# The decay rows of a Mamba scan made by two short products a step in place of eight full-precision ones

## The chip, the cores and the metric

The program runs on one core of a Trainium2 chip. Its time is the device time of one launch in microseconds (us); lower is better. Before the change three runs took 888.22, 882.91 and 885.21 us, median 885.21.

## The reference

Two transformer-like blocks over 256 tokens of width 1024, in float32. The first has two kinds of attention and a mixture of 32 experts; it is not touched. The second begins with a Mamba-2 mixer, and the change lies in its chunked scan. There are 32 heads in 4 groups of 8, a state of 128, a head width of 64, and two chunks of 128 tokens. With dtA = dt * A and acum its running sum inside a chunk, the scan computes for each head h:

```python
# decay[l, s] = exp(acum[l] - acum[s]) for s <= l, else 0
y_intra = einsum('blsgh,bsghp->blghp', cb[..., None] * decay, xdt)
y_inter = einsum('blgn,bghpn->blghp', C_k, state) * exp(acum)[..., None]
```

Here cb is C B^T of the group and xdt is x * dt. So for each head a 128 x 128 matrix exp(acum[l] - acum[s]) is wanted, with l along one axis and s along the other. After it come the gate z, a norm by group, the output projection, an embedding step, a stick-breaking attention and a last embedding step.

## The kernel before

Everything is one program with one instruction stream for each engine, in an order written out by hand; engines wait for each other by counting semaphores, each written as wait_ge(semaphore, count). Nothing is planned by a scheduler.

Large products are made from float32 weights split in a high part (ScalarE copies it, function hi, L625) and a low part (VectorE subtracts, function lo, L1057). `product` (L1581 to L1583) then runs three single-pass matmuls of 128 x 512 for each of 4 row tiles and each of 2 token tiles: 24 for one unit of weights. Weights come in units of 1 MB over SyncE's queue into a ring of slots (L577).

The convolution stage of the mixer is a loop over ci = 0 to 5. TensorE makes 96 matmuls of 128 x 256 in each (L1853 to L1855), ScalarE takes them out (L785), VectorE does the taps (conv, L1386) and then splits two more units (L1057). TensorE starts round ci only when the convolution of round ci-2 is done and the low parts of its own two units are ready. After ci = 1, TensorE makes the running sums: for each chunk one matmul with the triangle of ones (L1864), and one for the total (L1865), into bank 5. VectorE copies them to `acum` (L1395) and forms `toend` (L1396), after which it signals acum_ready. `acum` has tokens in the partitions and heads in the columns.

Then TensorE makes the first two units of the gate z (product for AT_Z), waits for z_ready, acum_ready and cb_ready (L1879 to L1881), and enters the scan. ScalarE meanwhile applies silu to z (L778), loads another function table and takes the exponentials of `toend` (L802) and of acum (L803); the latter signals decay_ready. GpSimd waits for that signal (L1002) before its first scan step.

The scan has eight steps k, one for each chunk c and group g. TensorE's order is step_in(0), then for k = 0 to 7: step_in(k+1), a product of z (only k = 0 to 5), step_out(k).

- step_in(k): four transposes of x into bank k % 2 (L1890), then the decay rows of 8 heads into banks 2 and 3 (L1897). For each head the stationary operand is one column of dtA broadcast over 128 columns and the moving one the triangle of ones, so that each partition receives the running sum along its row. Each full-precision matmul is two records in the trace, 16 a step. Before it refills bank 2 + b, TensorE waits until VectorE has taken the step before out of it (seg_ready).
- ScalarE copies x out (L821). VectorE makes xdt (L1423), then for each head subtracts acum and adds the mask (L1429, eight instructions, four for each bank). ScalarE takes exp of each half (L826), GpSimd multiplies by cb (L1012).
- step_out(k): one matmul for the state (L1912, in the second chunk L1914) and eight of 64 columns (L1917). ScalarE copies the state (L816) in the first chunk; VectorE adds up y (L1408, in the second chunk L1410, L1411, L1413).
- The products for k = 2 and k = 4 write banks 6 and 7, which ScalarE must first have emptied by the silu of z (L778) of the unit pair before. ScalarE reaches it behind the state copy of the step before and a table load.

After the eight steps GpSimd multiplies y by z (L954), and the norms and the transposes of y (L1942) lead to the output projection.

Of the kernel before, what the change touches and what calls it, by code (L numbers as in the profile page):

```python
# [70 lines left out]
    return out  # L71


CONSTS = ["ident", "tri_le", "tri_lt", "flip", "sufneg", "negones", "ones", "segmask", "strictmask", "fold", "iota", "iota_low", "passes", "neghalf"]


def constants():

    a, b = np.arange(P)[:, None], np.arange(P)[None, :]
    parts = {  # L80
        "ident": a == b, "tri_le": a <= b, "tri_lt": a < b, "flip": a + b == P - 1,
        "sufneg": -1.0 * (a >= b), "negones": -np.ones((P, P)), "ones": np.ones((P, P)),
        "segmask": np.where(a <= b, 0.0, NEG),
        "strictmask": np.where(a < b, 0.0, NEG),
        "fold": (a % SLOTS) == np.arange(SLOTS)[None, :],
        "iota": np.broadcast_to(np.arange(32.0), (P, 32)),
        "iota_low": np.broadcast_to(np.arange(32.0) - 99.0, (P, 32)),
        "passes": np.broadcast_to(SLOTS * np.arange(8.0), (P, 8)),
        "neghalf": np.full((P, 8), -0.5),
    }  # L90
    at, col = {}, 0
    for name in CONSTS:
        at[name] = (col, parts[name].shape[1])
        col += parts[name].shape[1]
    return np.concatenate([np.asarray(parts[n], np.float32) for n in CONSTS], 1), at


def two_blocks(nc, d, out):
# [4 lines left out]
    with ctx:  # L103
# [63 lines left out]
                    v = v.rearrange("p (a b c) -> p a b c", a=dims[0], b=dims[1])  # L167
                return v

        def over(ap, *dims):  # L170

            n = ap.shape[1]
            return ap.unsqueeze(2).to_broadcast([P, n, dims[0]])

        def repeat(ap, n):

            return ap.unsqueeze(1).to_broadcast([P, n, ap.shape[1]])

        def cols(ap, n):
            return ap.rearrange("p (a b) -> p a b", a=n)  # L180
# [74 lines left out]
        acum, toend, ea = B(TT, SSM_HEADS), B(SSM_HEADS), B(SSM_HEADS)  # L255
        negA = B(SSM_HEADS)
        ssy, rsy = B(8), B(8)
        state = hn[:, :, :].rearrange("p a b -> p (a b)")
        yT, yT_lo = xc[:, 0:16, :], xc_r[:, 0:16, :]
        yT_hi = z_r.rearrange("p a b -> p (a b)").rearrange("p (a b) -> p a b", a=16)  # L260
# [687 lines left out]
        def _(pool):  # L948
# [43 lines left out]
            norm(1)  # L992
            norm(2)

            for k in range(8):
                c, g = k // 4, k % 4
                y = ym[:, c, 512 * g:512 * g + 512]
                pool.wait_ge(xt_ready, k + 1)
                if k == 0:
                    pool.wait_ge(small_loaded, 16 * SMALL_LOADS)  # L1000
                    pool.wait_ge(cb_ready, 2)
                    pool.wait_ge(decay_ready, 1)  # L1002
                if c == 0:
                    pool.wait_ge(xdt_ready, k + 1)
                    if k >= 1:
                        pool.wait_ge(intra_ps, k)
                    pool.tensor_tensor(cols(xdte, 8), cols(xdt[:, k % 2, :], 8),
                                       over(toend[:, 8 * g:8 * g + 8], HD), ALU.mult).then_inc(xdte_ready, 1)
                for b in range(2):
                    pool.wait_ge(dec_ready, 2 * k + b + 1)  # L1010
                    v = cols(seg[:, k % 2, 512 * b:512 * b + 512], 4)
                    pool.tensor_tensor(v, v, repeat(cb[:, c, P * g:P * g + P], 4), ALU.mult).then_inc(m_ready, 1)  # L1012
                pool.tensor_tensor(cols(y, 8), cols(y, 8), over(headp[:, 2, 8 * g:8 * g + 8], HD), ALU.mult)\
                    .then_inc(xd_ready, 1)
                for j in {2: [0], 3: [1], 5: [2], 6: [3], 7: [4, 5]}.get(k, []):
                    y_z(j)
# [10 lines left out]
        def _(dve):  # L1027
            chain = [0]

            def link(ins):  # L1030

                chain[0] += 1
                ins.then_inc(dve_step, 1)
                dve.wait_ge(dve_step, chain[0])
# [358 lines left out]
            conv(1)  # L1393
            dve.wait_ge(cum_ps, 1)
            link(dve.tensor_copy(acum, cols(banks[5][:, 0:64], 2)))  # L1395
            dve.tensor_tensor(toend, banks[5][:, 64:96], acum[:, 0, :], ALU.subtract).then_inc(acum_ready, 1)  # L1396
            for ci in range(2, 6):
                conv(ci)
# [145 lines left out]
        def _(pe):  # L1544
# [298 lines left out]
            for ci in range(6):  # L1843
# [15 lines left out]
                if ci == 1:  # L1859

                    pe.wait_ge(dtA_ready, 1)
                    b = banks[5]
                    for c in range(TT):
                        pe.matmul(b[:, 32 * c:32 * c + 32], C("tri_le"), dtA[:, c, :], start=True, stop=True)  # L1864
                    pe.matmul(b[:, 64:96], C("ones"), dtA[:, 0, :], start=True, stop=True).then_inc(cum_ps, 1)  # L1865

            pe.wait_ge(xc_ready, 2)
# [11 lines left out]
            pe.wait_ge(z_ready, 2)  # L1879
            pe.wait_ge(acum_ready, 1)  # L1880
            pe.wait_ge(cb_ready, 2)  # L1881

            def step_in(k):

# [7 lines left out]
                for b in range(2):  # L1892
                    if k >= 1:
                        pe.wait_ge(seg_ready, 2 * k - 1 + b)
                    for i in range(4):
                        h = 8 * g + 4 * b + i
                        ins = pe.matmul(banks[2 + b][:, P * i:P * i + P], dtA[:, c, h:h + 1].to_broadcast([P, P]),  # L1897
                                        C("tri_le"), start=True, stop=True)
                    ins.then_inc(rows_ps, 1)

            def step_out(k):
                c, g = k // 4, k % 4
# [208 lines left out]
```

## Time and profile before

| | us |
|---|---|
| median of 3 runs (882.91 to 888.22) | 885.21 |
| the profiled execution | 882.68 |
| its span in the profile | 880.9 |
| TensorE busy | 784.1 |
| VectorE busy | 430.0 |
| ScalarE busy | 340.4 |
| GpSimd busy | 101.6 |
| mean granted TensorE clock | 0.935 of full |

Busy times are unions of records, and the records of matmuls overlap; a busy TensorE is not one at its peak. What a matmul costs in a dense stretch is the distance from its start to the next one's, which is what the chain of waits lists for it. The granted clock is 1.00 (2.4 GHz) or 0.50 (1.2 GHz) at each moment, and a figure between them is the mean over a stretch that holds both.

### The profile page before, as it was taken

The page shows a single profiled execution, that of the slowest core. Times are in us where ns is not written, and L with a number is a line of the kernel's source. Part 1 is how long each engine was busy: PE and PEld are TensorE (multiplying, and loading weights), DVE is VectorE, ACT ScalarE, POOL GpSimd, SP SyncE. Part 2 cuts the span into 40 slices and gives each one's busy share as a digit, 9 for nine tenths or more (in the row PEclk, how much of TensorE's full clock was granted, in tenths as well). Part 3 has the DMA queues.
Part 4 walks back from the last instruction along what each step waited for, and adds up shares of the span by engine and source line. Part 5 has one row for each costly group of instructions (what it writes and reads, how often), then busy time and mean ns, then how long its engine had stood idle before and what let it go on. Part 6 is the DMA issues. An engine that isn't in the chain of part 4 may idle for free.

```text
span 880.9 us, 11877 instructions
## 1 busy us (share of the span) xinstructions
PE 784.1 (89%) x4806; PEld 597.6 (68%) x4806; DVE 430.0 (49%) x722; ACT 340.4 (39%) x511; POOL 101.6 (12%) x118
## 2 busy tenths in 40 slices
PE   3899998989998678768999899779998999898997
PEld 2688667865654234328999788668876887676775
DVE  2657355461111110147777555856549645455462
ACT  3555234211000000034656556425446445746331
POOL 0032110000000000010000266530000404000000
PEclk9999769999999897898999999869999999897999
DMA  8786601979999999991555333105553555111201
GB/s 308 217 285 257 268 0 48 424 294 393 421 404 420 420 420 421 413 387 73 192 192 191 115 104 102 65 1 203 190 162 127 189 191 191 49 48 48 88 9 48
DMA packets 66552, 184.50 MB, mean 209 GB/s; under 512 B 10580, under 2 KB 12866, under 8 KB 55234
## 3 DMA queue, kind: packets, MB, share of 16 engines
q1 hardware_dynamic: 65934, 183.39, 55.3%
q8 instruction: 38, 0.62, 0.3%
q10 hardware_dynamic: 564, 0.36, 0.1%
q14 instruction: 16, 0.13, 0.1%
HBM read 182.67 MB, written 1.07 MB: 209 GB/s over the span
## 4 chain that ended last, share of the span: by engine, by line
PE 70%; DMA 10%; DVE 9%; ACT 5%; POOL 3%; issue 2%; SPq 2%; DVEq 0%; POOLq 0%; ACTq 0%
PE bank L1581 10%; PE bank L1583 10%; PE bank L1582 10%; PE bank L1758 4%; DMA ring<-in_w_gate 3%; DMA x_residual<-in_w_down 3%; DMA arena<-in_w_down 3%; PE bank L1853 3%; PE bank L1854 3%; PE bank L1855 3%; PE bank L1660 3%; PE bank L1732 3%; PE bank L1800 2%; PE bank L1769 2%; DVE ring_r L1057 2%; PE bank L2021 2%
## 5 line engine op out<-in xcount | busy, mean ns | idle before, releaser
L1057 DVE TENSOR_TENSOR ring_r<-ring,ring_r 128x2048 fp32r<-128x2048 f32 x72 | 165.8, 2321 | 43.9 <-ACT ring_r L625 43.7
L1581 PE MATMUL bank<-ring_r 128*128 128x512 f32 x352 | 142.7, 405 | 11.4 <-DVE hT_r L1066 6.8
L625 ACT ACTIVATE ring_r<-ring 128x2048 fp32r<-128x2048 f32 x72 | 136.7, 1914 | 41.8 <-PE bank L1583 35.9
L1583 PE MATMUL bank<-ring_r,hT_r 128*128 128x512 f32 x352 | 138.9, 395 | 0.0
L1582 PE MATMUL bank<-ring_r 128*128 128x512 f32 x352 | 138.7, 394 | 0.0
L1581 PEld LDWEIGHTS bank<-ring_r 128*128 128x128 f32 x352 | 67.3, 191 | 27.5 <-issue 8.8
L1583 PEld LDWEIGHTS bank<-ring_r,hT_r 128*128 128x128 f32 x352 | 67.1, 191 | 14.6
L1582 PEld LDWEIGHTS bank<-ring_r 128*128 128x128 f32 x352 | 67.4, 192 | 13.7 <-issue 0.5
L1758 PE MATMUL bank<-ring,arena 128*32 128x256 f32 x640 | 66.1, 398 | 8.0 <-DMA ring<-in_w_gate 8.0
L1308 DVE TENSOR_TENSOR wr<-bank,wr 128x256 f32<-128x256 f32 x8 | 3.4, 425 | 132.8 <-ACT wr L746 132.8
L1758 PE MATMUL bank<-arena 128*32 128x256 f32 x384 | 54.4, 431 | 8.3 <-DMA arena<-in_w_gate 8.3
L972 POOL TENSOR_TENSOR rs<-ss 128x2 f32<-128x2 f32 x6 | 3.2, 528 | 460.4 <-ACT hn L616 460.4
L1853 PE MATMUL bank<-ring_r 128*128 128x256 f32 x192 | 54.9, 286 | 0.1
L1854 PE MATMUL bank<-hT_r,ring_r 128*128 128x256 f32 x192 | 54.6, 284 | 0.0
L1855 PE MATMUL bank<-ring_r 128*128 128x256 f32 x192 | 54.6, 284 | 0.0
L1758 PEld LDWEIGHTS bank<-ring,arena 128*32 128x32 f32 x640 | 32.1, 114 | 31.5 <-DMA ring<-in_w_gate 11.6
L1581 PE MATMUL bank<-ring_r,arena_r 128*128 128x512 f32 x96 | 38.6, 402 | 0.8 <-DVE arena_r L1347 0.8
L744 ACT ACTIVATE arena<-bank 128x256 f32<-128x256 f32 x8 | 3.1, 384 | 92.5 <-PE bank L1778 92.5
L1582 PE MATMUL bank<-ring_r,arena_r 128*128 128x512 f32 x96 | 38.1, 397 | 0.0
L1583 PE MATMUL bank<-ring_r,arena_r 128*128 128x512 f32 x96 | 38.0, 396 | 0.0
L1853 PEld LDWEIGHTS bank<-ring_r 128*128 128x128 f32 x192 | 37.2, 194 | 0.3 <-issue 0.2
L1758 PEld LDWEIGHTS bank<-arena 128*32 128x32 f32 x384 | 24.0, 123 | 19.7 <-DMA arena<-in_w_gate 10.6
(289 smaller groups left out, 1401.4 us busy)
## 6 DMA issues: line engine op xcount, KB each, us to landing
ring<-in_w_up SPq DMA_DIRECT2D x28, 1024.0 KB, 23.9
arena<-in_w_gate SPq DMA_DIRECT2D x20, 1024.0 KB, 21.4
ring<-in_m_in SPq DMA_DIRECT2D x20, 1024.0 KB, 7.6
arena<-in_w_down SPq DMA_DIRECT2D x16, 1024.0 KB, 22.5
ring<-in_w_in SPq DMA_DIRECT2D x12, 1024.0 KB, 7.6
ring<-in_w_gate SPq DMA_DIRECT2D x12, 1024.0 KB, 15.2
ring<-in_m_out SPq DMA_DIRECT2D x8, 1024.0 KB, 5.0
ring<-in_ple_gate SPq DMA_DIRECT2D x8, 1024.0 KB, 4.9
```

The lines of the kernel that those rows point to most:

```text
L625: act.activation(w_hi(h, of), ring[:, of.slot(of.split[h]), :], ACT.Copy).then_inc(w_hi_ready, 1)
L1057: dve.tensor_tensor(ring_r[:, slot, :], ring[:, slot, :], w_hi(h, of).bitcast(F32), ALU.subtract)\
L1581: pe.matmul(banks[bank0 + t][:, :], a, wh[:, k, :], start=kt == 0, stop=False)
L1582: pe.matmul(banks[bank0 + t][:, :], a, wl[:, k, :], start=False, stop=False)
L1583: ins = pe.matmul(banks[bank0 + t][:, :], b, wh[:, k, :], start=False, stop=kt == n_kt - 1)
L1660: pe.matmul(bank[:, lo:hi], qT_a[r0:r0 + HD, pair, P * t:P * t + P], kT_a[r0:r0 + HD, pair, 0:n], start=True, stop=False)
L1732: ins = pe.matmul(banks[4 + b][:, P * k:P * k + P], hn[:, t, P * kt:P * kt + P], sel[:, q % 2, t, :], start=t == 0, stop=t == 1)
L1758: ins = pe.matmul(banks[6 + q % 2][SLOTS * e:SLOTS * e + SLOTS, HIDDEN * i:HIDDEN * i + HIDDEN], xg[:, kt, SLOTS * e:SLOTS * e + SLOTS], c ...
L1769: ins = pe.matmul(banks[2 * t + half][:, :], selwT_q[:, P * t:P * t + P], dn[:, 512 * half:512 * half + 512], start=False, stop=False, ski ...
L1853: pe.matmul(bank, wh, hT_hi[:, kt, :], start=kt == 0, stop=False)
L1854: pe.matmul(bank, wh, hT_lo[:, kt, :], start=False, stop=False)
L1855: ins = pe.matmul(bank, wl, hT_hi[:, kt, :], start=False, stop=kt == KT - 1)
```

## The change

The decay rows no longer come from dtA at each step. Once, after the running sums, TensorE makes the sums a second time turned: heads in the partitions, tokens in the columns, in two copies (partitions 0 to 31 and 32 to 63), by four matmuls with a stationary operand of 32 columns. VectorE copies them to SBUF (`rowT`). GpSimd rounds them to the high part, replaces the second copy by the low part, and multiplies by a mask of heads so that `rowD` holds, for each chunk, 8 blocks of 128 columns, block j with only the rows of the heads that are j in their group. A small table `pick_r` has ones in the rows of the group's heads. In a step one product of 64 rows by 512 columns then fills a bank with the rows of four heads, high and low part added by the contraction. TensorE waits for decay_ready to reach 2 before the scan, and so does GpSimd. That semaphore is counted up once by GpSimd behind the new work and once by ScalarE at L803.

```diff
-CONSTS = [..., "fold", ...]
+CONSTS = [..., "headmask", "groupmask", ...]
-        "fold": (a % SLOTS) == np.arange(SLOTS)[None, :],
+        "headmask": (a % PER_GROUP) == np.arange(8)[None, :],
+        "groupmask": (a % SSM_HEADS) // 8 == np.arange(4)[None, :],
...
-        def over(ap, *dims):
+        def over(ap, *dims, rows=P):
...
-            return ap.unsqueeze(2).to_broadcast([P, n, dims[0]])
+            return ap.unsqueeze(2).to_broadcast([rows, n, dims[0]])
...
+        rowT, rowT_r = B.twin(TT, P)
+        _, split_r = B.twin(TT, P)
+        _, rowD = B.twin(TT, 8, P)
+        _, pick_r = B.twin(4)
...
# GpSimd, behind norm(2)
+            pool.wait_ge(acum_ready, 1)
+            pool.tensor_copy(pick_r[0:64, :], C("groupmask")[0:64, :])
+            link(pool.tensor_copy(split_r[0:64, :, :], rowT[0:64, :, :]))
+            link(pool.tensor_tensor(split_r[32:64, :, :], rowT[32:64, :, :], split_r[32:64, :, :].bitcast(F32),
+                                    ALU.subtract))
+            for c in range(TT):
+                ins = pool.tensor_tensor(rowD[0:64, c, :, :], repeat(split_r[0:64, c, :].bitcast(F32), 8, 64),
+                                         over(C("headmask")[0:64, :], P, rows=64), ALU.mult)
+            ins.then_inc(decay_ready, 1)
...
-                    pool.wait_ge(decay_ready, 1)
+                    pool.wait_ge(decay_ready, 2)
...
# VectorE
             link(dve.tensor_copy(acum, cols(banks[5][:, 0:64], 2)))
+            dve.tensor_copy(rowT[0:64, :, :], cols(banks[5][0:64, 128:384], 2))
...
# TensorE, behind ci = 1
                         pe.matmul(b[:, 32 * c:32 * c + 32], C("tri_le"), dtA[:, c, :], start=True, stop=True)
+                    for c in range(TT):
+                        for r0 in (0, 32):
+                            pe.matmul(b[r0:r0 + 32, 128 + P * c:256 + P * c], dtA[:, c, :], C("tri_le"),
+                                      start=True, stop=True)
...
# TensorE, before step_in(0)
             pe.wait_ge(cb_ready, 2)
+            pe.wait_ge(decay_ready, 2)
...
# TensorE, step_in
-                    for i in range(4):
-                        h = 8 * g + 4 * b + i
-                        ins = pe.matmul(banks[2 + b][:, P * i:P * i + P], dtA[:, c, h:h + 1].to_broadcast([P, P]),
-                                        C("tri_le"), start=True, stop=True)
-                    ins.then_inc(rows_ps, 1)
+                    pe.matmul(banks[2 + b][:, :], pick_r[0:64, g:g + 1].to_broadcast([64, P]),
+                              rowD[0:64, c, 4 * b:4 * b + 4, :].rearrange("p a b -> p (a b)"),
+                              start=True, stop=True).then_inc(rows_ps, 1)
```

## Rows read from the trace of the kernel before

**Rows 1.** The page: busy time of TensorE, and the chain's shares by engine.
```profile
PE 784.1 (89%) x4806; PEld 597.6 (68%) x4806; DVE 430.0 (49%) x722; ACT 340.4 (39%) x511; POOL 101.6 (12%) x118
PE 70%; DMA 10%; DVE 9%; ACT 5%; POOL 3%; issue 2%; SPq 2%; DVEq 0%; POOLq 0%; ACTq 0%
```

**Rows 2.** Groups of instructions by form, TensorE: busy us and mean ns | idle before.
```profile
L1897 PE MATMUL bank<-consts,arena 128*128 128x128 f32 x128 | 15.8, 277 | 1.2 <-DVE arena L1429 1.2
```

**Rows 3.** The chain of waits, 491 to 509 us: start, share in us, what.
```profile
491.85 1.28 ACT L802
...
493.40 0.23 ACT arena L803
493.63 0.49 ACT arena L821
...
494.91 1.04 DVE arena L1429 x4
496.00 2.19 PE bank L1897 x16
...
506.71 1.79 PE bank L1897 x16
...
508.73 0.23 PE bank L1582
```

**Rows 4.** The chain of waits, 517 to 565 us.
```profile
518.52 1.09 ACT arena L778 x2
...
562.46 0.50 ACT arena L821
...
564.30 0.68 DVE arena L1423
```

**Rows 5.** The timeline, TensorE in the scan: start, us, line, [idle before <-releaser].
```profile
491.93 0.63 PE L1890 MATMUL bank<-consts,arena 128*128 128x128 f32 x4 [1.22 <-issue]
...
519.66 0.50 PE L1581 MATMUL bank<-ring_r 128*128 128x512 f32 x1 [0.85 <-ACT arena L778]
...
562.44 1.10 PE L1914 MATMUL bank<-hn,arena 128*128 128x512 f32 x2 [0.20 <-DVE arena L1413]
```

**Rows 6.** The timeline, ScalarE and GpSimd in the scan.
```profile
496.69 2.53 POOL L1012 TENSOR_TENSOR arena<-arena 128x512 f32<-128x512 f32 x2 [0.56 <-ACT arena L826]
...
517.75 4.61 POOL L1012 TENSOR_TENSOR arena<-arena 128x512 f32<-128x512 f32 x2
...
555.99 0.63 ACT L826 ACTIVATE arena<-arena 128x512 f32<-128x512 f32 x1 [5.21 <-DVE arena L1429]
```

**Rows 7.** The chain of waits in the convolution stage.
```profile
430.55 0.36 PE bank L1864 x4
...
454.31 0.36 PE bank L1853
```

**Rows 8.** The timeline, VectorE in the convolution stage.
```profile
441.89 0.22 DVE L1395 COPY arena<-bank 128x64 f32<-128x64 f32 x1
...
449.68 4.49 DVE L1057 TENSOR_TENSOR ring_r<-ring,ring_r 128x2048 fp32r<-128x2048 f32 x2
```

**Rows 9.** The timeline, TensorE in the experts: matmuls with 32 stationary columns.
```profile
250.06 0.39 PE L1758 MATMUL bank<-arena 128*32 128x256 f32 x3
...
250.28 0.39 PE L1758 MATMUL bank<-arena 128*32 128x256 f32 x3
```

**Rows 10.** The chain of waits, stick-breaking attention: 384 columns on 128 rows, 256 on 64.
```profile
776.00 0.65 PE bank L2047 x2
...
777.26 0.63 PE bank L2036 x2
```

**Rows 11.** Stretches: us, busy of PE, PEld, DVE, ACT, POOL, granted clock, DMA share, GB/s.
```profile
494.00:496.00 2.00, 0.78 (x8) 0.54 (x7) 1.78 (x6) 0.14 (x2) 0.92 (x1) 1.00 0.61 230
568.00:570.00 2.00, 0.00 (x0) 0.00 (x0) 1.97 (x3) 0.33 (x2) 2.00 (x3) 0.52 0.00 0
588.00:590.00 2.00, 2.00 (x9) 1.65 (x8) 0.68 (x2) 0.00 (x0) 0.00 (x0) 0.86 0.00 0
```

More of the change, by code:

```diff
@@ L71, in bucket_onehot @@
     return out
-CONSTS = ["ident", "tri_le", "tri_lt", "flip", "sufneg", "negones", "ones", "segmask", "strictmask", "fold", "iota", "iota_low", "passes", "neghalf"]
+CONSTS = ["ident", "tri_le", "tri_lt", "flip", "sufneg", "negones", "ones", "segmask", "strictmask", "headmask", "groupmask", "iota", "iota_low", "passes", "neghalf"]
 def constants():
@@ L168, in view, with repeat @@
                 return v
-        def over(ap, *dims):
+        def over(ap, *dims, rows=P):
             n = ap.shape[1]
-            return ap.unsqueeze(2).to_broadcast([P, n, dims[0]])
-        def repeat(ap, n):
-            return ap.unsqueeze(1).to_broadcast([P, n, ap.shape[1]])
+            return ap.unsqueeze(2).to_broadcast([rows, n, dims[0]])
+        def repeat(ap, n, rows=P):
+            return ap.unsqueeze(1).to_broadcast([rows, n, ap.shape[1]])
         def cols(ap, n):
```

## The prediction

> **What bounds the kernel now.** I read the page first, then the chain of waits through the second block, then the timelines of the stages that the change touches, and last the granted clock by stretches. TensorE is busy for 784 of 881 us and holds 70% of the chain [rows 1]. The replaced instructions are 128 records, 15.8 us in all [rows 2]; that is the most that could go by the diff's words.
>
> The chain says where they lie on the path. In the scan a step's 16 records take 1.79 us (at 506.71, [rows 3]), next to matmuls of `product` at 0.23 us each. But the scan is not TensorE's alone. Its start hangs on ScalarE and VectorE: silu of z, table load, two small exponentials, the copy of x, four subtractions, and only then the second step's rows, at 496.00 [rows 3]. The products behind steps 2 and 4 wait for ScalarE's silu: TensorE sat idle 0.85 us for it at 519.66 [rows 5], and the same again at 541.37, since ScalarE can begin it (518.52, [rows 4]) only behind the step_out before. The end of the scan hangs on VectorE and GpSimd.
>
> **The change, part by part.**
>
> *One step's rows on TensorE.* Out: 1.79 us [rows 3]. In: two single-pass matmuls of 512 columns, 2 x 0.23 = 0.46 (508.73, [rows 3]). That they have 64 rows does not shorten them: in the attention 256 full-precision columns on 64 rows take no less a column than 384 on 128 rows. There the 128-row pair takes 0.65, so 256 columns should take 2/3 of it, 0.43, and the pair that enters the 64-row form shows 0.63, 0.20 more [rows 10]. I add 0.2 for entering. Leaving also meets a change from full to single precision, which the step before has too, so I add nothing more. A step loses 1.79 - 0.46 - 0.2 = 1.1 us. Bounds: 1.33 with no toll, 0.9 with it paid twice.
>
> The Trainium skill, "TensorEngine Tiling (Array Packing)", Key Properties, says that changing the tiling mode, not only the tile, drains the engine. By it the toll falls due on leaving as well, a step would lose 0.9 and three steps 0.6 us less than in my sum. [...]
>
> *The start.* New in front of step_in(0) is the wait for decay_ready to reach 2. GpSimd's part of it is long done (below). ScalarE's part comes from L803, which runs from 493.40 to 493.63 [rows 3]; TensorE entered the scan at 491.93 [rows 5]. So it enters 1.75 us later, at about 493.7. Queued behind it are the transposes; ScalarE waits for them with its copy of x, and VectorE for that. The transposes take 0.63 [rows 5], so the copy starts at 494.4 and not at 493.6, and all behind it is 0.8 late: VectorE's first four subtractions end at 496.8, the second four 1.04 later at 497.8. The second step's rows need both. Their second product issues at 497.85 and ends its turn at 498.1; the product of z follows with the toll of a change of form at 498.2 to 498.3. Before, the rows went on until 496.00 + 2.19 = 498.19 [rows 3]. So what steps 0 and 1 save is eaten by the new wait: I take a loss of 0.1, bounds a gain of 0.1 and a loss of 0.4.
>
> *Steps 2 to 7.* Step 2's rows stand between step_out(0) and a product that waits for nothing: 1.1 gained. Step 3's stand before the silu wait. That wait is set by step_out(1), which moved with the path, and not by the rows, so the 0.85 idle becomes 1.95 and nothing is gained. Step 4 gains 1.1, step 5 nothing (the same wait), step 6 gains 1.1. Step 7's rows are followed by step_out(6), which already waited for VectorE's sum (0.20 at 562.44, [rows 5]); nothing. That sum follows step_out(5), so it moves with the path.
>
> What is late next? ScalarE and VectorE move only with step_out(1) and step_out(3), so by 2.1, until the last step. Step 7's xdt on VectorE begins at 564.30, and ScalarE's copy that it needs ends at 562.96 [rows 4]: 1.3 of slack against a difference of 1.1. It holds, barely. GpSimd needs 4.61 for the pair of multiplications when VectorE splits weights beside it and 2.53 otherwise [rows 6]; in step 2 they end at 522.4, and TensorE wants them after 24 x 0.23 = 5.5 us of product from 519.66, at 525.2. It moves with TensorE there, and where it falls behind by another 1.1 it still has some of those 2.8. If the cover were gone, the three gains of 1.1 would shrink to what is left, and GpSimd's pace would show as a wait before L1912. From the last exponentials (555.99 is the step before them, [rows 6]) the tail is one chain and moves as a block.
>
> Sum of the scan: 3 x 1.1 - 0.1 = 3.2 gained (bounds 3 x 0.9 - 0.4 = 2.3 and 3 x 1.33 + 0.1 = 4.1).
>
> *The four turned sums.* They stand behind ci = 1, where TensorE is the chain without a gap; six full-precision records around them take 0.09 to 0.11 each [rows 7]. Four matmuls are 8 records of 128 columns, at 1.79 / 16 = 0.11 each 0.9 us in series. With 32 stationary columns, four in different partitions start together: groups of four repeat every 0.22 [rows 9]. Here two and two can pair: 0.45. One change of form in and out adds 0 to 0.4. Bounds 0.45 and 1.3; I take 0.7, nearest to the paired row plus a toll. It is paid in full.
>
> *VectorE's copy.* 256 columns where 64 take 0.22 [rows 8]; at most 0.22 x 4 = 0.9, by its columns nearer 0.4. It falls into a gap of 2.4 us in which VectorE waits for ScalarE's taps. Nothing. Uncovered it would cost itself, since the split of the next two units ends at 454.17 [rows 8] and TensorE starts round 4 at 454.3 [rows 7]: no slack there.
>
> *GpSimd's five instructions.* They begin at about 442.8. A pair of 512-column multiplications takes 2.53 [rows 6], so the two of 1024 columns take twice that, 5.1, and the three small ones 1 to 1.5: done by 449.5, over 40 us before TensorE asks. If it ran under VectorE's splits, its speed would be halved (4.61 for 2.53) and a split that it overlaps slowed by some 0.5 us, straight onto TensorE at 454.3. The splits start at 449.68 + 0.7. I take 0; bounds 0 and 0.9.
>
> Total: 3.2 - 0.7 = 2.5 us gained at full clock; bounds 4.1 - 0.45 = 3.6 gained, and 2.3 - 1.3 - 0.9 = 0.1 gained. Against the profiled execution, 882.68 (span 880.9), that is 880.2. That execution lay 2.5 under the median of 885.21, so from the median 882.7.
>
> *The clock.* TensorE was idle from 490.7 to 491.9 and from 494.8 to 496.0, with the granted clock at 1.00 (first of [rows 11]). After the scan it idled about three us from 565.3, and the clock fell to 0.50 at 568 and came back only at 588.5, 3.7 us after dense products resumed (second and third of [rows 11]). Those nine products took 0.43 each where 0.23 is usual: 1.8 us lost. In the changed kernel TensorE has 3.0 us idle before step_in(0), then about one us of work, 2.1 us idle, 0.2 us of work, and 0.8 idle: 7 us with little in them. I think a fall there likelier than not. Part of the slow time then passes while TensorE waits, so I take 1.2 of the 1.8 (bounds 0 and 1.8, plus what slow rows add). The forecast is 882.7 + 1.2 = 883.9 us.
>
> **The rivals.**
> 1. The clock holds: 882.7. For it speaks 494 to 496 at 1.00 with 1.2 idle; against it the length of the new gap.
> 2. Slower. The clock falls at the start and also in both silu waits, which grow to 1.95 us of idle each, behind rows and transposes that are short. Each costs 1.8 as at 585 to 588, since dense products follow at once: 1.2 + 1.8 + 1.8 = 4.8 lost against 2.5 gained, 887.5. It decides from 2.5 us of slow dense work on. For it: such falls occur elsewhere in this trace; against: 0.85 of idle there brought none, and it must happen three times.
> 3. The waits of the trace are not binding and every step's saving comes through: 8 x 1.1 - 0.7 = 8.1 gained, 877.1. For it only that the replaced records stand in the chain; against it the 0.85 us waits and the chain's passage through ScalarE.
> 4. GpSimd's work collides with VectorE's splits, or its multiplications in the scan hold step_out: 0.9 and up to 1.1 lost, which leaves 0.5 gained, 884.7 at full clock and about 886 with a fall.
>
> **How the numbers follow.** Forecast 0.40, rival 1 0.25, rival 2 0.13, rival 3 0.10, rival 4 0.12. The three runs of before spread over 5.3 us, so each case is some 2 us wide on either side. The range is 879.5 to 888.0: it leaves out most of rival 3 and the upper tail of rival 2. A measurement of this kernel tells about 0.5% (4.4 us) from no change: under 880.8 is faster, over 889.6 slower. Rival 3, a fifth of rival 1 and a tenth of the forecast make faster 0.19; a quarter of rival 2 and the tails of the rest slower 0.06; the same 0.75.
>
> **What would show it.** The new rows as 2 records a step at 0.23, with a toll near 0.2 before the first; TensorE's entry into the scan behind L803, about 3 us after the last product; the product behind step 1 starting no earlier against its surroundings than before; idle of about 1.95 before the products behind steps 2 and 4, released by L778; the scan from the last product of z's first pair to the first matmul of the output projection 3.2 us shorter at full clock; 0.45 to 1.3 us more between ci = 1 and ci = 2. Wrong would be: idle before L1912 released by GpSimd, a gain in the steps with a silu wait, a wait for GpSimd's count at the start, or a full clock all through the first 10 us of the scan.

## The result and the profile after

The changed kernel took 891.07 us in the median of 18 executions (885.63 to 912.86), beside 885.24 for the kernel before on the same chip; the ratio is 1.0050 with a 95% interval of 1.0028 to 1.0071. Some executions of every kernel run at a lower granted clock all through and take some 2% longer: the medians in this text count them, the ratios and their intervals do not. A second measurement gave 1.0025 (1.0002 to 1.0049). So the change costs 2 to 4 us. The prediction was 883.9, a gain of 1.3 under the median, with a range up to 888.0: it had the wrong side, and the median lies outside the range.

The profiled execution took 894.22 us (span 892.4) where that of before took 882.68 (span 880.9). Most of those 11.5 us are not the change's: 8.5 of them are there before the convolution stage starts, in stages with the same instructions, where this execution had 71.7 us at half clock and that of before 61.4. (The second profile of the changed kernel, from experiment six, starts that stage at 410.6 us, and two more of kernels without the short rows, three and nine, at 408.8 and 408.6, where that of before starts it at 403.4.) I therefore compare by stages, as distances between the starts of TensorE's records:

| stage, us | before | after | after, second profile |
|---|---|---|---|
| convolution stage, turned sums in it | 74.01 | 74.68 | 75.34 |
| two units of z, wait, up to step_in(0) | 14.52 | 16.36 | 16.36 |
| step_in(0) to step_out(0) | 11.59 | 12.23 | 12.28 |
| to step_out(1), (3), (5), each | 10.31 | 9.35 | 9.35 |
| to step_out(2), to step_out(4) | 11.41, 11.41 | 11.41, 13.01 | 11.41, 11.41 |
| to step_out(6) | 5.19 | 5.75 | 6.02 |
| to step_out(7), to the first transpose of y | 15.83 | 15.83 | 15.82 |
| transposes of y and the products among them, up to the next transposes (L1963, now L1982) | 32.07 | 32.41 | 33.06 |
| sum of it, against before | | +2.8 | +2.8 |

Of the second profile's 75.34 in the first row, 0.66 is not the change's either. The clock was at 0.50 for the first 4.9 us of that stage there, in the other two profiles for 3.4 us, and the profile of experiment five, which has the rows of before, shows 4.7.

The page: busy time of TensorE and the chain's shares, which answer to [rows 1]. TensorE has 104 instructions fewer and is 5.6 us longer busy, since its records are longer at half clock; the shares of the chain did not move.
```profile
PE 789.7 (88%) x4702; PEld 597.3 (67%) x4702; DVE 431.4 (48%) x723; ACT 340.6 (38%) x511; POOL 109.7 (12%) x123
PE 70%; DMA 10%; DVE 9%; ACT 5%; POOL 3%; issue 2%; SPq 2%; DVEq 0%; POOLq 0%; ACTq 0%
```
The groups of TensorE's instructions by form: the 128 records of [rows 2] are 16, and the turned sums are 8.
```profile
L1916 PE MATMUL bank<-arena_r 64*128 64x512 f32 x16 | 6.6, 485 | 1.5 <-DVE arena L1445 1.5
L1883 PE MATMUL bank<-consts,arena 128*32 128x128 f32 x8 | 0.6, 279 | 0.0
```
The chain of waits of the changed kernel in its second step (start, share in us, what), which answers to the 1.79 and 0.23 of [rows 3]:
```profile
518.38 0.65 PE bank L1916 x2
519.03 0.43 PE bank L1597
519.69 0.23 PE bank L1599
```
The rows hold the path for 0.65, and the product behind them takes 0.43 where one in the dense stretch takes 0.23: 0.20 more on entering the 64-row form and 0.20 more on leaving it. The chain goes by the ends of the records; from start to start the transposes, the rows and the first product took 2.47 us before and take 1.52 now, so the two tolls together are what is sure.

The timeline of TensorE in the scan of the changed kernel (start, us, line, what; idle time before it and its releaser), which answers to [rows 5]:
```profile
502.95 0.63 PE L1911 MATMUL bank<-consts,arena 128*128 128x128 f32 x4 [3.07 <-ACT arena L809]
503.50 0.72 PE L1916 MATMUL bank<-arena_r 64*128 64x512 f32 x2
504.16 0.66 PE L1911 MATMUL bank<-consts,arena 128*128 128x128 f32 x4
506.09 0.79 PE L1916 MATMUL bank<-arena_r 64*128 64x512 f32 x1 [1.27 <-DVE arena L1445]
507.12 0.79 PE L1916 MATMUL bank<-arena_r 64*128 64x512 f32 x1 [0.24 <-DVE arena L1445]
507.85 0.79 PE L1597 MATMUL bank<-ring_r 128*128 128x512 f32 x1
...
530.37 0.50 PE L1597 MATMUL bank<-ring_r 128*128 128x512 f32 x1 [1.99 <-ACT arena L784]
...
551.13 0.50 PE L1597 MATMUL bank<-ring_r 128*128 128x512 f32 x1 [1.99 <-ACT arena L784]
...
573.40 2.05 PE L1933 MATMUL bank<-hn,arena 128*128 128x512 f32 x2 [1.90 <-DVE arena L1429]
```
The entry into the scan hangs on ScalarE's exponential (3.07 idle), both silu waits are 1.99 where they were 0.85, and step_out(6) waits 1.90 for VectorE's sum of y where it waited 0.20. The product at 507.85 has a record of 0.79 us: that is the slow clock.

Stretches of the changed kernel (us, busy of PE, PEld, DVE, ACT, POOL, granted clock, DMA share, GB/s), the scan's start and the second silu wait, beside the full clock in the first of [rows 11]:
```profile
502.00:504.00 2.00, 1.05 (x6) 0.71 (x6) 0.00 (x0) 1.15 (x4) 0.00 (x0) 1.00 1.04 404
504.00:506.00 2.00, 0.82 (x6) 0.42 (x4) 1.69 (x6) 0.21 (x1) 0.83 (x1) 0.70 0.17 65
506.00:508.00 2.00, 1.67 (x3) 0.72 (x3) 1.07 (x5) 1.53 (x3) 1.44 (x2) 0.50 0.00 0
508.00:510.00 2.00, 2.00 (x5) 1.61 (x6) 0.00 (x0) 2.00 (x2) 2.00 (x3) 0.50 0.00 0
510.00:512.00 2.00, 2.00 (x7) 1.54 (x7) 1.88 (x6) 0.14 (x2) 0.29 (x1) 0.59 0.00 0
...
550.00:552.00 2.00, 0.87 (x4) 0.74 (x5) 1.30 (x1) 2.00 (x3) 2.00 (x1) 1.00 0.01 2
552.00:554.00 2.00, 2.00 (x8) 1.57 (x7) 0.00 (x0) 1.98 (x5) 0.21 (x1) 0.65 0.00 0
554.00:556.00 2.00, 2.00 (x6) 1.56 (x5) 1.94 (x7) 1.46 (x2) 0.00 (x0) 0.50 0.00 0
```
Once it has fallen the clock stays at 1.2 GHz into the dense products: five and seven records lie in two us at 508 to 512, where ten or eleven do at full clock (502 to 506 in experiment two, below). The clock fell at 504.81 and came back at 511.63, and again from 552.59 to 556.01.

### The profile page after: what moved, and what is told of

Read it like the earlier page. It is cut to its first block, busy times and chain, and to the rows that moved or that the text cites. A ratio compares the mean times of both kernels' runs of the same rounds, so it can differ in the third digit from the quotient of the medians.

```text
span 892.4 us, 11675 instructions
## 1 busy us (share of the span) xinstructions
PE 789.7 (88%) x4702; PEld 597.3 (67%) x4702; DVE 431.4 (48%) x723; ACT 340.6 (38%) x511; POOL 109.7 (12%) x123
## 4 chain that ended last, share of the span: by engine, by line
PE 70%; DMA 10%; DVE 9%; ACT 5%; POOL 3%; issue 2%; SPq 2%; DVEq 0%; POOLq 0%; ACTq 0%
PE bank L1597 11%; PE bank L1598 10%; PE bank L1599 10%; PE bank L1774 4%; DMA ring<-in_w_gate 3%; DMA arena<-in_w_down 3%; DMA x_residual<-in_w_down 3%; PE bank L1869 3%; PE bank L1676 3%; PE bank L1748 3%; PE bank L1870 3%; PE bank L1816 3%; PE bank L1871 3%; DVE ring_r L1072 2%; PE bank L1785 2%; PE bank L2040 2%
## 5 line engine op out<-in xcount | busy, mean ns | idle before, releaser
L1597 PE MATMUL bank<-ring_r 128*128 128x512 f32 x352 | 145.0, 412 | 13.7 <-DVE hT_r L1081 6.8
L1598 PE MATMUL bank<-ring_r 128*128 128x512 f32 x352 | 141.0, 401 | 0.0
L1599 PE MATMUL bank<-ring_r,hT_r 128*128 128x512 f32 x352 | 140.8, 400 | 0.0
L1597 PEld LDWEIGHTS bank<-ring_r 128*128 128x128 f32 x352 | 68.4, 194 | 32.3 <-issue 10.4
L1598 PEld LDWEIGHTS bank<-ring_r 128*128 128x128 f32 x352 | 68.7, 195 | 14.0 <-issue 0.5
L1869 PEld LDWEIGHTS bank<-ring_r 128*128 128x128 f32 x192 | 37.1, 193 | 0.3 <-issue 0.2
L1401 DVE SCALAR_TENSOR_TENSOR arena<-bank,ccol,arena 128x255 f32<-128x255 f32 (+2 forms) x72 | 29.7, 475 | 15.5 <-ACT arena L791 15.1
## 6 DMA issues: line engine op xcount, KB each, us to landing
ring<-in_w_up SPq DMA_DIRECT2D x28, 1024.0 KB, 23.9
```

Source lines behind the costliest of these rows:

```text
L1401: ins = dve.scalar_tensor_tensor(v, src, w, v, ALU.mult, ALU.add)
L1597: pe.matmul(banks[bank0 + t][:, :], a, wh[:, k, :], start=kt == 0, stop=False)
L1598: pe.matmul(banks[bank0 + t][:, :], a, wl[:, k, :], start=False, stop=False)
L1599: ins = pe.matmul(banks[bank0 + t][:, :], b, wh[:, k, :], start=False, stop=kt == n_kt - 1)
L1869: pe.matmul(bank, wh, hT_hi[:, kt, :], start=kt == 0, stop=False)
```

## The experiments

My theory after the comparison: the short rows take away work that had kept TensorE's clock at 2.4 GHz, and the new wait lengthens the idle time in front of them; the falls of the clock cost more than the rows save. Rivals: the wait costs by its length on the path alone; the clock would have fallen by chance; the rows save less than their records say. "Idle matmuls" below are extra products of 128 x 512 on operands that are in SBUF, into a bank that is overwritten next; nobody reads them. Everything else is computed as in the reference. What a kernel gained or lost is the ratio times 886 us.

**One: the wait without ScalarE's part.** GpSimd counts its rows on a semaphore of its own count, and TensorE waits for that.
```diff
-            ins.then_inc(decay_ready, 1)
+            ins.then_inc(acum_ready, 1)
...
-                    pool.wait_ge(decay_ready, 2)
+                    pool.wait_ge(decay_ready, 1)
...
-            pe.wait_ge(acum_ready, 1)
+            pe.wait_ge(acum_ready, 2)
             pe.wait_ge(cb_ready, 2)
-            pe.wait_ge(decay_ready, 2)
```


> The changed kernel, but TensorE waits for GpSimd's part alone (acum_ready counted to 2) and no longer for ScalarE's exponential. Theory C (the clock): the new wait made 7 us with little TensorE work, the clock fell there and the first product ran slowly. Without the wait TensorE enters the scan right behind the silu of z, as in the kernel before, idle 1.2 us; the clock stays at 1.00 up to the product behind step 1, which starts 0.85 us earlier than in the kernel before. Gain over the kernel before 0.85 + 3.3 - 0.6 = 3.5 us, near 881.7. Theory P (the path only: wait, turned sums and changes of form cost what they cost, the clock has no part): 1.75 us less than the changed kernel's 891.1, so 889.3, slower than before by 4.

Measured: 883.59 us, ratio 0.9963 (0.9931 to 0.9995). The next time, further down, it gave 886.41 and 0.9995 (0.9964 to 1.0026); together a gain of about 2 us over the kernel before, of which the second measurement alone is not clear of nothing, and some 5 under the changed kernel. In the profile the entry takes 14.52 again. But the clock was at 0.50 from 505.15 to 511.98 even so, and the stretch to step_out(0) took 13.65. The expected full clock did not come: the wait is a loss of 1.8 us on the path, and the clock falls without it too.

**Two: the gaps filled, the wait left in.** 12 idle matmuls before the wait for z_ready and 8 before step 1's rows.
```diff
+            filler(banks[3], 12)
             pe.wait_ge(z_ready, 2)
...
+                if k == 1:
+                    filler(banks[6], 8)
                 for b in range(2):
```


> The changed kernel with its wait, plus 12 matmuls of 512 columns whose result nobody reads while TensorE waits before step_in(0), and 8 before step 1's rows. Theory C: the granted clock stays at 1.00 until the end of step 1 and the scan up to the first step_out takes 2 to 3 us less than in the changed kernel; in all 3 us less, near 888, or 885 if the falls behind it in the silu waits also go because they came from the same shift. Theory P: no change, 891, or up to 0.5 more.

Measured: 884.45 us, ratio 0.9959 (0.9927 to 0.9990). The timeline of TensorE in this kernel:
```profile
493.78 2.88 PE L1901 MATMUL bank<-ring_r 128*128 128x512 f32 x12
497.01 0.63 PE L1918 MATMUL bank<-consts,arena 128*128 128x128 f32 x4 [0.35 <-ACT arena L809]
...
498.63 2.07 PE L1901 MATMUL bank<-ring_r 128*128 128x512 f32 x8
500.63 1.05 PE L1925 MATMUL bank<-arena_r 64*128 64x512 f32 x2
501.61 0.50 PE L1597 MATMUL bank<-ring_r 128*128 128x512 f32 x1
```
Its stretches (columns as above):
```profile
500.00:502.00 2.00, 1.94 (x8) 0.95 (x7) 1.13 (x5) 1.47 (x3) 1.44 (x2) 1.00 0.00 0
502.00:504.00 2.00, 2.00 (x11) 1.65 (x10) 0.00 (x0) 2.00 (x2) 2.00 (x3) 1.00 0.00 0
504.00:506.00 2.00, 2.00 (x10) 1.68 (x9) 1.81 (x6) 0.14 (x2) 0.39 (x1) 1.00 0.00 0
```
The wait ends at the same exponential, step_in(0) is as late (16.37), and yet the clock holds 1.00 and the stretch to step_out(0) takes 10.15 instead of 12.23. Twenty more matmuls made the kernel faster: the 2.1 us are the clock, not the length of the wait. (One of the two silu waits further on brought a fall here as well, 13.00 us to step_out(2).)

**Three: the wait alone, in the kernel before.**
```diff
             pe.wait_ge(acum_ready, 1)
             pe.wait_ge(cb_ready, 2)
+            pe.wait_ge(decay_ready, 1)
```


> The kernel before, where TensorE also waits for ScalarE's last small exponential before it enters the scan; nothing else. Theory P: it enters 1.7 us later, and since the copies behind it were only waiting for ScalarE until 493.6, the product behind step 1 starts 0.8 us later: 0.8 us slower than before, 886.0. Theory C: in this kernel the idle is 3 us but two full-precision row groups of 1.8 us follow; the clock falls in some executions, 1 to 3 us slower in all, and the profile shows a fall between 492 and 500 if it is one of them.

Measured: 887.39 us, ratio 1.0014 (0.9983 to 1.0044). The timeline of TensorE at the entry:
```profile
499.16 1.09 PE L1891 MATMUL bank<-consts,arena 128*128 128x128 f32 x4 [3.07 <-ACT arena L803]
```
The stretches of this kernel at the scan's start:
```profile
496.00:498.00 2.00, 0.09 (x1) 0.00 (x0) 0.58 (x1) 1.86 (x3) 0.00 (x0) 1.00 0.39 36
498.00:500.00 2.00, 0.84 (x4) 0.87 (x5) 0.00 (x0) 0.97 (x3) 0.00 (x0) 0.54 1.02 393
500.00:502.00 2.00, 2.00 (x12) 2.00 (x11) 0.70 (x2) 0.60 (x1) 0.16 (x1) 0.50 0.28 103
```
With the long rows the wait makes the clock fall too, at 498.16, still inside the idle time, and it stays at 0.50 while TensorE works without a gap. The stretch from the convolution stage's end to step_out(0) is 29.13 against 26.11, 1.85 of which is the later entry. In the whole time that isn't resolved from nothing (up to 3.9 us by the interval).

**Four and five: silu of z ahead of the state's copy.** ScalarE takes the silu that the next product waits for before it copies the state, first on the kernel of experiment one, then on the kernel before.
```diff
-                if 1 <= k <= 4:
-                    state_copy(k - 1)
                 if k in (2, 4, 6):
                     z_silu(k // 2)
+                if 1 <= k <= 4:
+                    state_copy(k - 1)
```


> As e1_own_count, and ScalarE takes the silu of z ahead of the state copy in the steps that have both, so that it no longer waits for step_out. If the two waits of 1.99 us before the products behind steps 2 and 4 are what swallowed the saved rows, they go and the kernel is 2 x 1.99 = 4 us faster than e1_own_count. If the silu was not the binding wait (it only came last in the profile), it is the same as e1_own_count within 1 us.

Measured: 881.55 us, ratio 0.9941 (0.9912 to 0.9970), 1.9 us better than the same without the order, where 4 were expected. Every step to step_out(1) up to (5) takes 9.35: the silu waits are gone, worth 2 x 2.06 in the stages. The timeline of ScalarE in this kernel shows the table load start at once behind the exponential instead of behind step_out:
```profile
517.43 0.63 ACT L832 ACTIVATE arena<-arena 128x512 f32<-128x512 f32 x1 [0.40 <-DVE arena L1445]
518.09 1.28 ACT L784 ACT_TABLE_LOAD   x1
519.38 1.08 ACT L784 ACTIVATE arena<-bank 128x512 f32<-128x512 f32 x2
520.76 0.60 ACT L822 ACTIVATE hn<-bank 128x512 f32<-128x512 f32 x1 [0.29 <-PE bank L1935]
```


> The kernel before with only ScalarE's silu of z put ahead of the state copy. If the 1.99 us waits of the changed kernel are the 0.85 us waits of the kernel before plus the saved rows, this gains 2 x 0.85 = 1.7 us over the kernel before. If the new order is worth the same 4 us here as on the changed kernel, the waits were not what hid the saved rows.

Measured: 883.54 us, ratio 0.9937 (0.9907 to 0.9968), 5.6 us gained where 1.7 were expected and the two steps explain 2.2 (11.41 to 10.31, twice). I can't place the rest: the one profiled execution took 904.18 us, with 114.8 us at half clock ahead of the convolution stage where before has 61.4, and its scan starts at full clock. By the whole time the order gave more on the kernel before (5.6) than on the changed one (1.9), by the stages less (2 x 1.10 against 2 x 2.06); the ratios are uncertain by some 3 us each, so the stages are the better witness. In the whole time the two kernels are then within half a us of each other (0.9941 with the change and its own count, 0.9937 without the change), since the changed one's clock still falls at the start (0.50 from 498.68 to 505.51).

**Six: the changed kernel again**, to see whether the loss is chance.

> The changed kernel once more, on the same chip as the others. Theory C: its mean granted clock lies near 0.925 in nearly all runs, where the kernel before has 0.933, and its time 3 to 6 us over the kernel before. If the first result was chance in the stages ahead of the change, it comes out within 1 us of the kernel before.

Measured: 890.32 us, ratio 1.0025 (1.0002 to 1.0049), and in the profile the clock at 0.50 from 504.26 to 511.09, in the same place as in the first. The mean clock of its timed executions was 0.924 in the median, as in the first measurement, against 0.933 for the kernel before; the highest in the 22 executions that count in the two ratios was 0.928. The loss isn't chance.

**Seven and eight: order, own count and idle matmuls together.** Seven is experiment four with 5 idle matmuls before the wait for z_ready and 8 before step 1's rows; eight adds 14 before step_out(7) and 9 behind it, and 5 and 3 among the transposes of y.
```diff
+            filler(banks[3], 5)
             pe.wait_ge(z_ready, 2)
...
+                if k == 7:
+                    pe.wait_ge(z_ready, 8)
+                    filler(banks[6], 14)
                 step_out(k)
+            filler(banks[6], 9)
...
```


> As e4_own_silu_first, plus 5 idle matmuls before step_in(0) and 8 before step 1's rows. In e4's profile the clock still fell at 498.7 for 6.8 us and the first step_out came 2.9 us later than it would at full clock. If the little work between steps 0 and 1 is what makes it fall, the fillers hold it at 1.00 and the kernel is 2 to 3 us faster than e4_own_silu_first (near 0.9915 of the kernel before). If the fall needs the longer idle of ScalarE's wait, nothing changes.

> As e7_silu_first_filler, plus idle matmuls in the waits at the end of the scan and between the transposes of y (14, 9, 5 and 3). In every profile so far the clock falls there for 20 to 27 us and comes back only inside the output projection. If it holds, step_out(7), the transposes and the first nine products run at full clock: 2 to 4 us faster than e7. If the fillers stand in the way of the transposes more than they help, it is slower than e7.

Measured: seven 877.98 us, ratio 0.9891 (0.9858 to 0.9923); eight 877.33, ratio 0.9878 (0.9835 to 0.9922). The fall at the start is gone in both (11.1 and 11.2 to step_out(0) behind the short entry of 14.47). The stretch of eight with the least work in it:
```profile
496.00:498.00 2.00, 1.09 (x4) 0.37 (x2) 1.62 (x7) 0.98 (x2) 1.44 (x2) 1.00 0.00 0
```
Eight cuts the half-clock time at the scan's end from 23.9 to 6.8 us in the profile, and gains 1.3 us in the stages, which the whole time can't tell from nothing.

**Nine and ten: the same order and idle matmuls on the kernel before**, beside eight once more, to part what the rows bring from what the rest brings.

> The kernel before, with its eight full-precision products a step, in the order with silu first, and with the idle matmuls of the last kernel: 5 of 128 x 512 before the scan, 14 before step_out(7), 9 behind it, 5 and 3 among the transposes of y (none before step 1's rows, which are long enough here). It separates what the short rows bring from what order and idle matmuls bring. If the short rows are worth their 0.96 a step where TensorE is the limit, less 0.7 for the turned sums, this kernel is slower than the changed one with all of it by 6 x 0.96 - 0.7 - 0.6, about 4.5 us now that all silu waits are gone: 881.8. If the order and the idle matmuls did all the good and the rows none: 877.5, equal to it within 1.

> The changed kernel with POOL's own count, silu first and all idle matmuls once more, beside the one above on the same chip. The theory that the rows are worth their 0.96 a step: 877.3 again, 4.5 us under the kernel before with the same order and idle matmuls. The rival that order and idle matmuls did all of it: no difference between the two.

Measured: nine 882.55 us, ratio 0.9958 (0.9929 to 0.9986); ten 875.61, ratio 0.9906 (0.9870 to 0.9942). The ratios lie 4.6 us apart where 4.5 was expected if the rows are worth 0.96 a step, and none if they brought nothing. Going by the two intervals that difference is uncertain by about 4 us either way, so alone it only just speaks against nothing; in the stages it is 4.1, every step of 10.31 being 9.35. So by the traces the short rows are worth what was said as soon as TensorE is the limit of each step and its clock holds, and the times agree.

**Eleven and twelve: is it the first gap or the second?** Eleven is experiment one again, twelve is experiment two without the 8 idle matmuls.

> The changed kernel with GpSimd's own count once more, beside the next one. Its first profile had a granted clock of 0.924 where its timed executions had 0.935 in the median. If removing ScalarE's count works by sparing the fall of the clock at the scan's start, a profile at 0.935 shows 1.00 there and some 11 us from the first transposes to step_out(0); if it only shortens the path by 1.8 us, the clock is 0.50 there again and that stretch takes 13.6 as before. Time 883.6 again by both.

> The changed kernel with 12 idle matmuls (128 x 512, result unread) in the new 3 us wait before step_in(0), and none in the idle stretch before step 1's rows. If it is the new wait that makes the clock fall, this alone holds 1.00 through the start and gives 884.4, as both fillings did. If the 2.3 us with hardly any work behind the transposes would do it alone, the clock falls as in the changed kernel: 887 to 890.

Measured: eleven 886.41 us, ratio 0.9995 (0.9964 to 1.0026); twelve 883.50, ratio 0.9970 (0.9937 to 1.0003). The timeline of TensorE in eleven:
```profile
493.43 0.63 PE L1910 MATMUL bank<-consts,arena 128*128 128x128 f32 x4 [1.22 <-issue]
...
497.50 0.79 PE L1915 MATMUL bank<-arena_r 64*128 64x512 f32 x1 [2.20 <-DVE arena L1445]
```
Its stretches:
```profile
492.00:494.00 2.00, 0.78 (x6) 0.43 (x5) 0.70 (x1) 1.74 (x3) 0.00 (x0) 1.00 0.30 30
494.00:496.00 2.00, 1.30 (x7) 0.70 (x6) 0.28 (x1) 1.57 (x4) 0.00 (x0) 1.00 1.02 373
496.00:498.00 2.00, 0.50 (x1) 0.28 (x1) 2.00 (x8) 0.52 (x1) 1.04 (x1) 0.77 0.32 122
498.00:500.00 2.00, 1.76 (x4) 0.94 (x4) 0.48 (x2) 1.59 (x3) 1.82 (x2) 0.50 0.00 0
```
Here TensorE waits only for VectorE's subtractions, 2.2 us behind the transposes, after 1.2 idle before them, and the clock falls all the same, at 497.08. In the kernel before both idle times are 1.22: the second has grown because VectorE's pace sets when step 1's rows may start, and step 0's shorter rows are done about a us sooner. My theory that it takes the wait falls: the short rows are enough. The wait is enough too, with long rows (three). In twelve, with the first gap filled and the second open, the clock fell later and came back sooner (505.11 to 508.53), and the stretch to step_out(0) took 11.80, between the 10.15 with both filled and the 12.23 with none. Its time came out where I had put it for a clock that holds (884.4), though the profile shows a fall: a time alone does not tell the two apart.

All of it at the start, from the convolution stage's end to step_out(0), by profiles:

| kernel | ScalarE's wait | rows | idle matmuls | clock there | us |
|---|---|---|---|---|---|
| before | no | long | 0 | 1.00 | 26.11 |
| before, silu first (five) | no | long | 0 | 1.00 | 26.10 |
| before, all idle matmuls (nine) | no | long | 5 | 1.00 | 26.11 |
| wait alone (three) | yes | long | 0 | fell | 29.13 |
| own count (one, four, eleven) | no | short | 0 | fell | 28.17, 28.06, 28.09 |
| changed (first, six) | yes | short | 0 | fell | 28.59, 28.64 |
| twelve | yes | short | 12 | fell, briefly | 28.17 |
| two | yes | short | 12 + 8 | 1.00 | 26.52 |
| seven, eight, ten | no | short | 5 + 8 | 1.00 | 25.60, 25.65, 25.65 |

Each line is one profile of each kernel named in it. All five with short rows and no idle matmuls show the fall, and none of the three with long rows and no wait does.

Whether these stages account for the whole time: the sum of the stages of the first table, against before, beside the measured gain or loss.

| kernel | stages, us | measured, us (95%) |
|---|---|---|
| changed, first / six | +2.8 / +2.8 | +4.4 (2.5 to 6.3) / +2.2 (0.2 to 4.3) |
| one / eleven | +1.0 / +0.7 | -3.3 (-6.1 to -0.4) / -0.4 (-3.2 to 2.3) |
| two | +0.3 | -3.6 (-6.5 to -0.9) |
| three | +3.1 | +1.2 (-1.5 to 3.9) |
| four | -3.7 | -5.2 (-7.8 to -2.7) |
| five | -0.7 | -5.6 (-8.2 to -2.8) |
| seven | -6.7 | -9.7 (-12.6 to -6.8) |
| eight / ten | -7.9 / -8.0 | -10.8 (-14.6 to -6.9) / -8.3 (-11.5 to -5.1) |
| nine | -3.9 | -3.7 (-6.3 to -1.2) |
| twelve | +0.2 | -2.7 (-5.6 to 0.3) |

The two columns run together. One, two and five lie outside their intervals, by 1.4, 1.2 and 2.1 us, and seven by 0.1, all on the good side; one profile a kernel, in which the place of the falls wanders, doesn't settle that.

## Why the prediction was wrong

**The turned sums** were right: 0.7 forecast, 0.67 measured (74.68 - 74.01). So were the covers. The timeline of VectorE shows the copy at 0.42, as costed by its columns, and that of GpSimd the new work behind it, over by 456.5 (452.72 + 3.75) where the next of VectorE's splits starts at 458.86. It took 5.2 us; I had 6.1 to 6.6. VectorE first:
```profile
450.66 0.42 DVE L1411 COPY arena<-bank 64x256 f32<-64x256 f32 x1
...
453.92 5.03 DVE L1401 SCALAR_TENSOR_TENSOR arena<-bank,ccol,arena 128x255 f32<-128x255 f32 x12 [2.75 <-ACT arena L791]
458.86 2.28 DVE L1072 TENSOR_TENSOR ring_r<-ring,ring_r 128x2048 fp32r<-128x2048 f32 x1
```
and GpSimd in the same stretch:
```profile
451.31 0.18 POOL L1002 CAST arena_r<-consts 64x4 fp32r<-64x4 f32 x1 [46.98 <-DVE arena L1412]
...
452.72 3.75 POOL L1007 TENSOR_TENSOR arena_r<-arena_r,consts 64x1024 fp32r<-64x1024 f32 x2
```

**A step's rows**: 1.1 forecast, 0.96 measured, close to the lower bound of 0.9 for a toll paid twice. The term that was mis-sized is the toll on leaving, set at nothing and measured at 0.20 (the 0.43 above); over three steps it made the sum 3 x 0.14 = 0.4 us smaller. The Trainium skill, "TensorEngine Tiling (Array Packing)", Key Properties, says that changing the tiling mode drains the engine; leaving the 64-row form is such a change as well, and the trace agrees with 0.43 for the first product where 0.23 is usual.

**Which steps gain** was right: three by 0.96, those with a silu wait nothing, and the waits grew to 1.99 (1.95 forecast). **The end of the scan** was missed in one term. I had step_out(6) moving with VectorE's sum and nothing lost. VectorE's last addition of the sum now starts 0.56 us behind the start of GpSimd's product of y and z, where before it started 1.26 behind it, as that product ended. So it runs beside it: 1.26 us where 0.69 is usual. That is the 0.56 in the table (0.83 in the second profile, where the addition took 1.52), and no rival had it. The timelines of VectorE and GpSimd in the kernel before:
```profile
561.49 0.69 DVE L1413 TENSOR_TENSOR arena<-arena 128x512 f32<-128x512 f32 x1
...
560.23 1.28 POOL L954 TENSOR_TENSOR arena<-arena 128x512 f32<-128x512 f32 x1
```
The same in the changed kernel:
```profile
571.16 0.69 DVE L1427 TENSOR_TENSOR arena<-bank,arena 128x512 f32<-128x512 f32 x1
571.89 1.26 DVE L1429 TENSOR_TENSOR arena<-arena 128x512 f32<-128x512 f32 x1
...
571.33 1.27 POOL L960 TENSOR_TENSOR arena<-arena 128x512 f32<-128x512 f32 x1
```

**The start at full clock**: 0.1 loss forecast, bounds up to 0.4; experiment two, which holds the clock, shows 26.52 - 26.11 = 0.41. ScalarE's count did what was said, 1.84 us later (1.75 forecast).

So at full clock the change would have been worth 3 x 0.96 - 0.67 - 0.41 - 0.56 = 1.2 us, not 2.5.

**The clock** is the step that failed. I saw the fall at the start coming and priced it at 1.2, as nine slow products less what passes while TensorE waits. It costs 28.59 - 26.52 = 2.1 us, and 2.5 without ScalarE's wait (28.1 against 25.6): the slow stretch holds rows and their waits beside the nine dense products I counted, and little of it passed while TensorE would have waited anyway. I held a fall in the silu waits for unlikely because 0.85 us of idle brought none; one of the first profile's two did (13.01 against 11.41, 1.6 us), and one in experiment two, that is two of the twelve such waits in the six profiles that have them. At the scan's end the 20.5 us at half clock of before became 27.3 in the first profile and 23.9 in the second, and I had no term for that. That the short rows did it is not shown: four, which has them, shows 20.5 again, and five, which has not, 23.9. The sum of the first profile: 0.67 (turned sums) + 2.48 (start) - 2.88 (rows) + 1.60 (silu wait) + 0.56 (sum of y) + 0.34 (transposes of y) = 2.8 us lost. The forecast for the same stages was 1.3 gained. Of the 4.1 between them, 1.2 lies at the start (2.48 against 0.1 + 1.2), 1.6 in the silu wait, 0.3 in the transposes of y, 0.4 in the rows and 0.6 in the sum of y. The second profile has no fall in a silu wait and still loses 2.8, of which 0.7 is not the change's.

Of the rivals the second came nearest, which I gave 0.13: falls at the start and in the silu waits. It had 4.8 us for three falls; the runs show about 2.1 for the first in both profiles and 1.6 for one more in one of them. That its 887.5 lies so near the measured time is in part luck, since it had neither the smaller gain of the rows nor the slower sum of y. The third, that the waits don't bind, fell with the unchanged 11.41. The fourth was wrong in both its places; the collision that there was lay elsewhere. My sign for "what would show it wrong", a full clock in the scan's first 10 us, did not appear.

**What stays open**: why the kernel before gains 5.6 us from the silu order where two steps give 2.2; and the 4 us by which experiments one and two did better than their stages in their ratios, of which the intervals excuse all but 1.2 to 1.4. The changed kernel's mean clock, 0.924 against 0.933 over some 890 us, is about 16 us more at half clock. Its two profiles place 6.8 of such time at the scan's start, 3.4 in the silu wait of one of them and 3.4 to 6.8 at the scan's end, but also 9 to 10 ahead of the convolution stage, where nothing was changed; whether that part is chance the runs don't tell. And why the clock falls in some of the silu waits and not in others is open.

## What to carry to other kernels

Before short matmuls take the place of long ones, look at the idle time around them: the long ones may have been what kept the clock up. Here 13 idle matmuls at the scan's start, a count of its own for the new input and a reordered silu made a change that loses 2 to 4 us into a kernel that gains 8 to 11 (877.98 us, and 877.33 and 875.61 with more idle matmuls at the scan's end). Without the short rows the order and the idle matmuls gain 3.7, so the rows' own share is 4 to 5, and the interval of that is wide. Give a new input its own semaphore count, so that its reader doesn't also wait for whoever else counts there.

## What the runs showed of the hardware

- TensorE's clock fell from 2.4 to 1.2 GHz after 1.2 us idle, 1.9 us of transposes and short rows, and 1.8 us of the next idle time of 2.2 (eleven), where 1.2 us idle twice with 16 full-precision records a step left it at 1.00 ([rows 11], the first). With idle matmuls in both gaps it held. Where the clock fell at the scan's start in kernels without idle matmuls it stayed down for 6.8 us, and with the short rows that cost 2.1 to 2.6.
- The clock also fell inside an idle time of 3.07 us and stayed down while TensorE then worked without a gap (three: busy 2.00 of 2.00 us at 0.50).
- Two products of 64 rows in a row cost 0.20 us on entering and 0.20 on leaving the form beside products of 128 rows, by the chain of waits at full clock.
- A VectorE addition with both operands in SBUF took 1.26 us beside a GpSimd multiplication and 0.69 without; VectorE's instructions with one operand in a bank (L1426, L1427) stayed at 0.69 beside GpSimd's.
